# VectorE's way-in steps re-ordered around the attention heads' weights

**Profile.** The page is one execution under the profiler, slowest core; times in us unless marked ns, Lnnn a source line. Parts: engine busy times, 40 slices in busy tenths (PEclk is TensorE's granted clock), DMA queues, the critical chain, the costliest instruction groups (busy, mean ns, idle before and its releaser), DMA issues.

```text
span 1278.6 us, 15126 instructions
## 1 busy us (share of the span) xinstructions
PE 1240.9 (97%) x6111; PEld 558.8 (44%) x6111; DVE 401.0 (31%) x845; ACT 170.8 (13%) x299; POOL 108.8 (9%) x107
## 2 busy tenths in 40 slices
PE   8999999999999999999999999999999999999997
PEld 3488786659543333333333333333333333333332
DVE  6749785367432111111121111121111112111111
ACT  2042433011221000000100000000000000000002
POOL 4599200020000000000000000000000000000000
PEclk9999999999999999999999999999989999999999
DMA  8643386582789999999999999999999999999996
GB/s 254 175 165 133 94 127 244 210 318 98 301 341 428 429 428 426 427 429 428 427 428 427 426 427 429 428 427 429 427 427 427 429 427 429 429 429 428 427 427 256
DMA packets 55603, 455.96 MB, mean 357 GB/s; under 512 B 4840, under 2 KB 7088, under 8 KB 30720
## 3 DMA queue, kind: packets, MB, share of 16 engines
q1 hardware_dynamic: 52736, 450.80, 85.9%
q0 software_dynamic: 1664, 3.90, 2.5%
q10 hardware_dynamic: 1152, 0.52, 0.3%
HBM read 453.07 MB, written 1.61 MB: 356 GB/s over the span
## 4 chain that ended last, share of the span: by engine, by line
PE 80%; DMA 11%; DVE 4%; ACT 3%; issue 1%; SPq 0%; DVEq 0%
PE pt L1141 29%; PE pt L1163 16%; PE pt L603 6%; PE pt L630 6%; PE pt L1067 4%; PE pt L590 4%; PE pt L568 4%; PE pt L1051 4%; DMA ring<-in_w_e 3%; DMA stage<-in_w_e 3%; DMA low<-in_w_e 3%; PE pt L1132 2%; PE pt L640 2%; ACT wi_ L1301 1%; DMA stage<-in_w_in 1%
## 5 line engine op out<-in xcount | busy, mean ns | idle before, releaser
L1141 PE MATMUL pt<-ring,uT_ 128*64 128x512 f32 x1264 | 282.1, 595 | 6.5 <-DMA ring<-in_w_e 5.6
L1141 PEld LDWEIGHTS pt<-ring,uT_ 128*64 128x64 f32 x1264 | 88.2, 137 | 192.3 <-issue 178.1
L2065 DVE COPY ct_<-ct_ 128x2 f32 x31 | 5.2, 169 | 452.4 <-PE pt L1141 445.0
L1163 PE MATMUL pt<-ring,wi_ 128*64 128x512 f32 x560 | 124.5, 595 | 3.7 <-ACT wi_ L1301 3.7
L1141 PE MATMUL pt<-stage,uT_ 128*64 128x512 f32 x400 | 92.4, 609 | 4.9 <-issue 3.4
L1141 PE MATMUL pt<-low,uT_ 128*64 128x512 f32 x384 | 86.3, 595 | 1.5 <-DMA low<-in_w_e 1.5
L603 PE MATMUL pt<-spare,stage 128*128 128x256 f32 x384 | 84.2, 380 | 0.0
L1484 ACT ACTIVATE wi_<-pt 128x512 f32<-128x512 f32 x32 | 19.2, 598 | 472.4 <-PE pt L1141 472.4
L2147 DVE TENSOR_SCALAR wi_<-pt 128x512 f32<-128x512 f32 x32 | 22.1, 692 | 184.5 <-PE pt L1141 184.5
L603 PEld LDWEIGHTS pt<-spare,stage 128*128 128x128 f32 x384 | 72.5, 190 | 10.6 <-issue 0.7
L1163 PEld LDWEIGHTS pt<-ring,wi_ 128*64 128x64 f32 x560 | 39.0, 137 | 77.0 <-issue 72.0
(11 more groups left out here) (347 smaller groups left out, 1222.7 us busy)
## 6 DMA issues: line engine op xcount, KB each, us to landing
ring<-in_w_e SPq DMA_DIRECT2D x114, 2048.0 KB, 26.6
low<-in_w_e SPq DMA_DIRECT2D x38, 2048.0 KB, 26.2
stage<-in_w_e SPq DMA_DIRECT2D x36, 2048.0 KB, 28.1
stage<-in_w_in SPq DMA_DIRECT2D x16, 1024.0 KB, 6.9
stage<-in_w_xkv SPq DMA_DIRECT2D x8, 1024.0 KB, 5.2
ring<-in_w_mix_out SPq DMA_DIRECT2D x4, 1024.0 KB, 9.2
stage<-in_w_xq SPq DMA_DIRECT2D x4, 1024.0 KB, 17.7
ring<-in_w_xo SPq DMA_DIRECT2D x4, 1024.0 KB, 7.6
```

Source lines behind the costliest of these rows:

```text
L1141: last = pe.matmul(pt[PC][SLOTS * g:SLOTS * (g + 1), 512 * b:512 * (b + 1)], xT[:, k % 4, k // 4], ring_slot[n][:, c:c + 512], start=(k == ...
L1163: last = pe.matmul(pt[PD][SLOTS * h:SLOTS * (h + 1), at:at + 512], hidden[:, c, g], ring_slot[n][:, D * c + 512 * h:D * c + 512 * (h + 1)] ...
```

**Starting point.**

| what | value |
|---|---|
| time, median of 3 runs | 1281.23 us (1279.57 to 1283.65) |
| the profiled execution | 1280.41 us, span 1278.6 us |
| PE busy | 1240.9 us, 97% |
| DVE busy | 401.0 us, 31% |
| ACT busy | 170.8 us, 13% |
| POOL (GpSimd) busy | 108.8 us, 9% |
| HBM read | 453.07 MB, 356 GB/s with the writes over the span |

**Task.**

```python
# differential attention, per head: two softmaxes, one subtracted from the other
s = einsum('bqhcd,bkhd->bhcqk', q, k) * scale      # c = 2 score maps
p = softmax(s)
w = p[:, :, 0] - lam * p[:, :, 1]
o = einsum('bhqk,bkhe->bqhe', w, v)
...
# S5, per direction: x[l] = A x[l-1] + B u[l], y = Re(C x), all complex
bb_re = coef_re * b_re - coef_im * b_im
bb_im = coef_re * b_im + coef_im * b_re
_, _, xr, xi = lax.associative_scan(combine, (sa_re, sa_im, bu_re, bu_im))
y = einsum(xr, c_re) - einsum(xi, c_im)
...
# experts: top 4 of 32, each token block through w_e1[e], a clamped SwiGLU, w_e2[e]
```

**Change tried.** Of VectorE's five way-in steps two instead of one stand ahead of the first row maximum. Each of the other three is parted: the three operations of the real half come after a head's row maximum and before its weight factors, the three of the imaginary half after its weights. GpSimd's steps keep their order; they call the two halves in turn.

```diff
-        def way_in_step(eng, t, tmp, link):
+        def way_in_real(eng, t, tmp, link):
 
             ir, ii = (ipow[:, c, t, :].unsqueeze(2).to_broadcast([P, G, HG]) for c in range(2))
-            zr, zi = s5b[:, :, 0, t], s5b[:, :, 1, t]
+            zr = s5b[:, :, 0, t]
             link(eng.tensor_tensor(tmp, bbar[:, 0], ir, ALU.mult))
             link(eng.tensor_tensor(zr, bbar[:, 1], ii, ALU.mult))
             link(eng.tensor_tensor(zr, tmp, zr, ALU.subtract))
+
+        def way_in_imaginary(eng, t, tmp, link):
+
+            ir, ii = (ipow[:, c, t, :].unsqueeze(2).to_broadcast([P, G, HG]) for c in range(2))
+            zi = s5b[:, :, 1, t]
             link(eng.tensor_tensor(tmp, bbar[:, 1], ir, ALU.mult))
             link(eng.tensor_tensor(zi, bbar[:, 0], ii, ALU.mult))
             return eng.tensor_tensor(zi, tmp, zi, ALU.add)
...
             dve.wait_ge(S["tabp"], 1)
-            way_in(range(0, 1))
-            for h, times in enumerate((range(1, 2), range(2, 3), range(3, WAY_IN_SPLIT))):
+            for t in range(WAY_IN_SPLIT - 3):
+                way_in_real(dve, t, tmp_v, link)
+                link(way_in_imaginary(dve, t, tmp_v, link))
+            for h, t in enumerate(range(WAY_IN_SPLIT - 3, WAY_IN_SPLIT)):
                 row_max(h)
+                way_in_real(dve, t, tmp_v, link)
                 if h == 1:
                     dve.wait_ge(S["root"], 2)
                     dve.reciprocal(st[:, 6:8], st[:, 6:8]).then_inc(S["mrs"], 1)
...
                 weigh(h)
                 if h == 0:
                     lag0()
-                way_in(times)
+                last = way_in_imaginary(dve, t, tmp_v, link)
+                if h < 2:
+                    link(last)
+            last.then_inc(S["bp"], 1)
             row_max(3)
```

More of the change, by code:

```diff
@@ L522, in _ @@
             for t in range(WAY_IN_SPLIT, TC):
-                last = way_in_step(pool, t, tmp_p, link)
+                way_in_real(pool, t, tmp_p, link)
+                last = way_in_imaginary(pool, t, tmp_p, link)
                 if t < TC - 1:
@@ L1751, in weigh @@
                 last.then_inc(S["pwv"], 1)
[L1753 to L1760, removed]
             def lag0():
```

**Predicted.** TensorE was taken to wait at 66 to 160 us for VectorE's backlog, the DMA-bound expert stage following its start; removing waits of 1.43 + 1.14 = 2.57 us gave 1278.7 us, range 1276.4 to 1281.2.

**After the run.** About level: a run takes 0.23% less time than it did.

The changed kernel took 1278.49 us, the median of 22 runs (1276.86 to 1282.42), against 1282.64 us of the kernel before in as many (1279.13 to 1286.15). The ratio is 0.9977 with a 95% interval of 0.9968 to 0.9986: faster by 0.23%, about 3 us. It is an estimate from all the runs and not the quotient of the two medians, which lie 4.15 us apart (0.9968, at the edge of the interval). The prediction was 1278.7 us, 1276.4 to 1281.2.

The account below looks back on a forecast made before the run.

Parts of the forecast that it names:

- What bounds: At 66 to 160 us TensorE runs nearly without a gap and may wait for VectorE, shared between softmax and way-in tables.
- The sum: Before the turned blocks, TensorE's idle 1.43 us (VectorE's copy of taps) and 1.14 us (ScalarE's block copy) go: 2.57 us.
- That it carries to the end: After the stage, the 2.57 us likely carries through: TensorE's progress releases later loads, so the expert stream starts as much earlier.
- The real half is longer than the wait it fills: At head 0, a real half (about 4.3 us) makes the weights about a microsecond later, unseen by TensorE, busy until 103 us.
- The way-in tables: In VectorE's and GpSimd's stage before cross attention: tables done near 134 us, last row maximum at 137.6, about 4.3 us earlier.
- the forecast's way to a slower kernel: VectorE and GpSimd overlap and slow each other; three late head weights of about 1.5 us give 1285.5 us; slower 0.06.

**Why the prediction was right, and where its steps were off.**

The forecast was 1278.7 us against 1281.2 before, a gain of about 2.6 us; measured was a ratio of 0.9977, about 3 us.

- **What bounds.** The forecast said that between the scores and the cross attention TensorE runs almost without a gap, and that VectorE, late with the last head's row maximum because of its way-in work, is what it waits for. Shown. Before, the last row maximum started 4.3 us behind the end of the scores; after, it starts with their end, and TensorE's waits of 1.43 us (VectorE's copy of the lag taps, which stands behind that row maximum) and 1.14 us (ScalarE's copy of a turned block, behind late exponentials) shrink to 0.24 us and a new one of 0.16 us. From the first scores to cross attention's first product the stage took 74.56 us before and 72.09 us after. Those 2.47 us are the main cause of the measured gain: with only a third of VectorE's way-in work the stage still took 72.08 us, and with no way-in step ahead of the first scores it took 82.48 us and the kernel 1290.07 us.

- **The sum.** 1.43 + 1.14 = 2.57 us was forecast for the stage and 2.47 us measured. The row maximum itself came 4.3 us earlier; the other 1.8 us had been hidden behind work that TensorE still had, so the term had to be read from the waiting engine and not from the late one. That the two agree within 0.1 us is in part luck. The forecast put the new waits at nothing, and they are 0.24 + 0.16 = 0.40 us; on the other side TensorE's rows for the same 40 matmuls (the memory turn and four blocks) last 2.78 + 1.09 + 1.09 us where they lasted 1.04 + 1.94 + 2.29, which is 0.31 us less.

- **The level.** The forecast of 1278.7 us started from a median of 1281.2 us in 3 runs; in 22 runs the kernel before has a median of 1282.64 us. So 1278.49 us against 1278.7 is closer than the forecast of the difference was: by the medians the gain is 4.15 us, by the ratio about 3.

- **That it carries to the end.** The forecast let the shift go through in full. In the profiled pair 1.89 of 2.47 us were left at the expert stage's first product and 2.23 us at the last one. The missing 0.6 us was lost ahead of the expert stage: VectorE waited 2.03 us for the w_xq weights where it had waited 1.43, and TensorE 0.47 us behind it. That is how the transfers fell in one execution, not a rule: with the step moved ahead alone the wait was 1.57 us and 2.56 us arrived. The kernel with no way-in step ahead of the first scores shows the same for a delay: 7.92 us more in the stage and some 3 us of lower clock behind it make 11.23 us at the expert stage's first product, and 11.75 us are there at the last one. The measured 3 us (1.8 to 4.1 by the interval, times 1281 us) hold the forecast 2.6.

- **The real half is longer than the wait it fills.** The three operations of a real half take longer than VectorE's wait for head 0's exponentials. Head 0's weights were forecast about a microsecond late, unseen by TensorE. They end at 99.86 us, which is 98.67 less the offset (the 1.19 us by which the first scores of that execution were late), against 97.77 before: 0.9 us late, and in that execution TensorE was in the gate product until 104.3 us.

- **Where it was wrong.** The way-in tables were forecast done near 134 us; VectorE's part ended at 135.3 us and GpSimd's at 136.4 us, offset taken off, the latter 4.5 us later than before. The two engines slow each other: beside GpSimd most 128x512 products take VectorE 1.43 to 1.65 us, after it 0.69 us. Moving work into VectorE's idle time put more of it beside GpSimd; the page of the profile has VectorE busy for 9.7 us more and GpSimd for 4.5 us more with the same operations. This was the first half of the forecast's way to a slower kernel, and it came. The second half, a head's weights later than TensorE's turn of them, did not: the weights of heads 0 to 2 end 4.5, 3.0 and 5.3 us before that turn. The table was not late either: GpSimd's last operation ends at 137.63 us, and TensorE comes to the table only after 143.34 us of the same execution. (The forecast's 1285.5 us for that way is 0.2 us low: 1281.2 and three times 1.5 make 1285.7.) The Trainium skill, page "SBUF — State Buffer", section "SBUF: two separate sides", says that a VectorE operation with two SBUF inputs and a GpSimd one that reads SBUF exclude each other from a shared port pair, and that the one which starts first holds it for the whole instruction. The traces agree that the two hinder each other, with most operations about twice as long while GpSimd works and all of them short after its last one; that the pair is held for a whole instruction, no run here shows.

- **What the prediction did not see.** The change has two parts, and the forecast credited both in one sum. Each alone is enough for the stage: with only the step moved ahead the kernel took 1278.90 us, with only the steps in halves 1277.50 us (1281.53 us before in the same series), and both have the stage at 72.09 us to the hundredth. The last row maximum may be 1.3 us (first) or 1.7 us (second) late without TensorE noticing. There was one backlog, and either part clears enough of it. By time alone the three orders cannot be told apart, their intervals overlap, and that of the step moved ahead alone (0.9974 to 0.9999) barely leaves out no gain at all; that either part is enough is read from the profiles.

**What to carry to other kernels.**

Ask of a late engine how late the waiting one notices: here 4.3 us of lateness were worth 2.5 us, and once they were gone further relief of the same engine, even two thirds of its work left out, was worth nothing. An engine that is busy 31% of the span can still bound a stage through the order of its queue (in this stage, from 89 to 137 us, VectorE was busy for 37.79 of 48 us before the change); move work into its long waits before cutting any, and look for the slack of what that slows (here GpSimd, 4.5 us later and unseen). The Trainium skill, page "Perfetto Trace Analysis", section "Optimization Strategy", says to find the gaps of the engine that one optimizes for, within its regime, and what it waits for there; this case agrees, TensorE's two gaps of 1.43 and 1.14 us gave the sum.

**What the runs showed of the hardware.**

The spread of one kernel is larger than this change, and much of it goes with TensorE's granted clock. Of the 22 runs of the changed kernel the nine with a mean clock of 0.998 took 1276.86 to 1278.48 us, the three with 0.992 to 0.994 took 1282.25 to 1282.42 us. It is not all: with the halves alone, five runs at 0.996 took 1276.78 to 1280.65 us, and in the six profiles the first scores start anywhere from 87.28 to 89.33 us. One loss of clock can be seen in the profile of the changed kernel with only a third of VectorE's way-in work, against the same stretch of the changed kernel (busy times as above, PEclk third from the end), first the former:

```profile
361.00:369.00 8.00, 8.00 (x32) 4.09 (x32) 2.45 (x16) 1.32 (x6) 0.00 (x0) 0.57 0.99 412
```

```profile
360.00:368.00 8.00, 7.84 (x54) 5.10 (x54) 4.10 (x25) 4.24 (x8) 0.00 (x0) 1.00 1.02 417
```

The clock fell to 1.2 GHz for most of 8 us though TensorE had been busy for 20.00 of the 20 us before; two 128x512 float32 products took 2.06 us instead of 1.10. From the rows just ahead of it (L1016) to the expert stage's first product this profile took 13.09 us and the changed kernel's 10.12, so the clock cost about 3.0 us, as much as the whole gain of the change; the way to the experts is 3.16 us longer in all, and 3.06 us of it was still there at the end. What sets it off in some executions and not in others stays open. After a real idle time the same is seen in the kernel that had no way-in step ahead of the first scores: behind 8.15 us without work the next scores took 2.08 us instead of 1.14 (again 1.2 GHz; the granted clock is 0.75 as a mean from 127.3 to 136 us), and the rows that follow the wait were 2.1 us longer in all than those of before. So that wait cost a quarter more than its length.
